# A mixture-of-experts layer in fp32: six landing slots for raw expert weights, x1 plus the gated shared result kept in DRAM, block results copied out of PSUM by ScalarE alone

### Which function is being tuned?

```python
def _moe(h, w_router, b_router, w_gate, w_up, w_down, ws_gate, ws_up, ws_down):
    ...                                   # 8 experts per token, gate_w = weights of the choices
    slot_tok, slot_w, blk_e = ...         # assignments sorted by expert, padded to blocks
    def step(acc, blk):
        tok, w, e = blk
        xb = h_pad[tok]
        hid = jax.nn.silu(xb @ w_gate[e]) * (xb @ w_up[e])
        return acc.at[tok].add((hid @ w_down[e]) * w[:, None]), None
    routed, _ = lax.scan(step, ...)
    shared = (jax.nn.silu(h @ ws_gate) * (h @ ws_up)) @ ws_down
    return shared + routed[:t]

x = x + gt1 * _merge(...)                 # x1 in the kernel
tokens = _modulate(x, g_norm2, sh2, sc2)
x = x + gt2 * _moe(tokens, ...)
return _rmsnorm(x, g_final)
```

### What was edited?

- The low parts move to memory of their own at 52 KB, so a raw slot becomes free when its low part has been formed: SyncE waits on `mlo_done` (with a new table row, `olders`), and the wait on TensorE moves to ScalarE, ahead of its write of the high part. SyncE loads all three pieces of a block's expert in one body, the down piece a block earlier than before.
- That memory held `x1` and the shared result. The shared result is now multiplied by `gt2` when it leaves PSUM and added to `x1`; the sum (2 MB) is stored to DRAM behind the first two experts' loads, VectorE waits for this store in its second block, and the sum is loaded again (`xsh`) in the last stage behind the second load of rows. The first term of each token's sum is a plain multiply.
- ScalarE copies both halves of a block's result; VectorE copies none.

```diff
--- before.py
+++ after.py
@@ -1197,6 +1197,8 @@
         h2_dram = dram("h2_dram", [SEQ, D])
+        x1_dram = dram("x1_dram", [SEQ, D])
+        x1f, x1_out = sem("x1_shared"), sem("x1_out")
         with nc.Block() as block:
@@ -1276,6 +1278,8 @@
         T_EXPERT, T_NEW, T_COUNT, T_FILLS, T_BEFORE, T_PLACE = range(6)
+        olders = at("olders", [1, P], 9.25, I32)
+        T_OLDER = 6
         blkcol = at("blkcol", [P, 8], 203.5)
@@ -1320,7 +1324,7 @@
         mhi = at("mhi", [P, 6, 2048], 104, R)
-        mlo = at("mlo", [P, 6, 2048], 152, R)
+        mlo = at("mlo", [P, 6, 2048], 52, R)
         wraw = at("wraw", [P, 6, 2048], 152)
@@ -1337,9 +1341,9 @@
-         gu_done, silud, mhidd, hT_t, hT_hid, hT_lod, dn_done, y_a, y_d, slot_done, xg_zero, place_free) = (sem(n) for n in (
+         gu_done, silud, mhidd, hT_t, hT_hid, hT_lod, dn_done, y_a, slot_done, xg_zero, place_free, raw_free) = (sem(n) for n in (
-             "ex_gate_up ex_silu ex_hid ex_hidT ex_hidT_hi ex_hidT_lo ex_down y_act y_dve slot_col ex_x_zero ex_place_free".split()))
+             "ex_gate_up ex_silu ex_hid ex_hidT ex_hidT_hi ex_hidT_lo ex_down y_act slot_col ex_x_zero ex_place_free ex_raw_free".split()))
@@ -1385,12 +1389,12 @@
                 with sp.If(new == place + 1):
-                    e, n, before = (look(sp, row, b, most) for row, most in ((T_EXPERT, NE - 1), (T_COUNT, NE), (T_BEFORE, NBLK)))
+                    e, n = (look(sp, row, b, most) for row, most in ((T_EXPERT, NE - 1), (T_COUNT, NE)))
                     s = 3 * place + pc
 
-                        sp.wait_ge((gu0_done, gu_done, dn_done)[pc], before)
-                        sp.sem_inc(place_free, 1)
+                        sp.wait_ge(mlo_done[pc], sp.value_load(olders[0:1, DS(b, 1)], min_val=0, max_val=NE))
+                        sp.sem_inc(raw_free, 1)
                     if pc < 2:
@@ -1429,9 +1433,10 @@
                 for u in range(2):
-                    load(sp, 0, u, 0, None, 0)
-                    load(sp, 0, u, 0, None, 1)
-                    load(sp, 0, u, 1, None, 2)
+                    for pc in range(3):
+                        load(sp, 0, u, 0, None, pc)
+                sp.wait_ge(x1f, 2 * TT)
+                sp.dma_start(x1_dram.rearrange("(t p) d -> p t d", p=P), x1[:, :, :]).then_inc(x1_out, 16)
 
@@ -1537,6 +1542,7 @@
                 dch(dve, dve.tensor_reduce(col(T_COUNT), isbegun[:, :], AX.X, ALU.add))
+                dve.tensor_scalar(col(T_OLDER), col(T_COUNT), 2.0, 0.0, ALU.subtract, ALU.max)
                 dve.tensor_scalar(col(T_BEFORE), late8[:, 1:2], 1.0, 0.0, ALU.subtract, ALU.max)
@@ -1547,6 +1553,7 @@
                 dch(dve, dve.tensor_copy(blktab[0:1, 0:4, :], PS[0:1, B_CT, :].rearrange("p (r b) -> p r b", r=4)))
+                dch(dve, dve.tensor_copy(olders[0:1, :], PS[0:1, B_RK, 2 * P:3 * P]))
                 dve.tensor_copy(blktab[0:1, 4:6, :], PS[0:1, B_RK, 0:2 * P].rearrange("p (r b) -> p r b", r=2)).then_inc(tab_done, 1)
@@ -1578,7 +1585,10 @@
                     t, h = divmod(tile["t"], 2)
-                    dve.tensor_copy(shacc[:, t, 512 * h:512 * h + 512], PS[:, tile["bank"], :]).then_inc(emptied["D"], 1)
+                    half_cols = slice(512 * h, 512 * h + 512)
+                    dve.tensor_tensor(shacc[:, t, half_cols], PS[:, tile["bank"], :], gt2[:, half_cols], ALU.mult).then_inc(emptied["D"], 1)
+                    dve.wait_ge(emptied["D"], tile["nth"])
+                    dve.tensor_tensor(x1[:, t, half_cols], x1[:, t, half_cols], shacc[:, t, half_cols], ALU.add).then_inc(x1f, 1)
 
@@ -1604,7 +1614,7 @@
                 pe.wait_ge(blk_done, 1)
-                for row in range(6):
+                for row in range(7):
                     mm = pe.matmul(PS[0:1, B_CT if row < 4 else B_RK, row % 4 * P:(row % 4 + 1) * P], blkcol[:, row:row + 1], ident[:, :],
@@ -1626,10 +1636,9 @@
                 def body(i, u, k):
-                    load(sp, i, u, 0, k, 0)
-                    load(sp, i, u, 0, k, 1)
-                    load(sp, i, u, 1, k, 2)
-                steps(sp, body, 1, first=2)
+                    for pc in range(3):
+                        load(sp, i, u, 0, k, pc)
+                steps(sp, body, 0, first=2)
 
@@ -1645,7 +1654,6 @@
                     pool.wait_ge(y_a, b + 1)
-                    pool.wait_ge(y_d, b + 1)
                     pool.sem_inc(idx_seen, 1)
@@ -1669,6 +1677,10 @@
                             s = 3 * place + pc
+                            n, before = look(act, T_COUNT, b, NE), look(act, T_BEFORE, b, NBLK)
+                            with act.If(n > 2):
+                                act.wait_ge((gu0_done, gu_done, dn_done)[pc], before)
+                                act.sem_inc(place_free, 1)
                             act.wait_ge(wland[s], look(act, T_FILLS, b, NE) * (32 if pc < 2 else 16))
@@ -1703,7 +1715,8 @@
                             act.wait_ge(y_out[par], sent(i, u, 3))
-                        act.activation(ysb[:, par, 0:512], PS[:, 4 + 2 * par, :], ACT.Copy).then_inc(y_a, 1)
+                        act.activation(ysb[:, par, 0:512], PS[:, 4 + 2 * par, :], ACT.Copy)
+                        act.activation(ysb[:, par, 512:], PS[:, 5 + 2 * par, :], ACT.Copy).then_inc(y_a, 1)
 
@@ -1751,18 +1764,11 @@
 
-                def result(i, u, k):
-                    b, par, there = block_of(i, u, 3, k)
-                    if there:
-                        dve.wait_ge(dn_done, b + 1)
-                        if some(b - 1):
-                            dve.wait_ge(y_out[par], sent(i, u, 3))
-                        dve.tensor_copy(ysb[:, par, 512:], PS[:, 5 + 2 * par, :]).then_inc(y_d, 1)
-
                 def body(i, u, k):
+                    if isinstance(i, int) and (i, u) == (0, 1):
+                        dve.wait_ge(x1_out, 16)
                     rows_lo(i, u, k)
                     hidden_lo(i, u, k)
-                    result(i, u, k)
                     lo(i, u, 0, k, 0)
@@ -1812,7 +1818,6 @@
                             pe.wait_ge(y_a, b - 1)
-                            pe.wait_ge(y_d, b - 1)
                         s = DS(place * 3 + 2, 1)
@@ -1839,6 +1844,8 @@
         diag = at("diag", [P, TT, len(PE_K), P], 36)
+        xsh = at("xsh", [P, TT, D], 68)
+        xsh_in = sem("xsh_in")
         y_in = [sem(f"rows_in{i}") for i in range(NYB)]
@@ -1860,6 +1867,8 @@
                         sp.dma_start(gfr[:, :], bass.AP(tensor=g_final.tensor, offset=0, ap=[[0, P], [1, D]])).then_inc(gf_in, 16)
+                    if n == 1:
+                        sp.dma_start(xsh[:, :, :], x1_dram.rearrange("(t p) d -> p t d", p=P)).then_inc(xsh_in, 16)
                 for t in range(TT):
@@ -1907,8 +1916,12 @@
                             dve.wait_ge(summed, n)
-                        dve.scalar_tensor_tensor(out=shacc[:, t, :], in0=yb[:, part % NYB, k % HK, :], scalar=wk[:, t, k:k + 1], in1=shacc[:, t, :],
-                                                 op0=ALU.mult, op1=ALU.add).then_inc(summed, 1)
+                        if m:
+                            dve.scalar_tensor_tensor(out=shacc[:, t, :], in0=yb[:, part % NYB, k % HK, :], scalar=wk[:, t, k:k + 1],
+                                                     in1=shacc[:, t, :], op0=ALU.mult, op1=ALU.add).then_inc(summed, 1)
+                        else:
+                            dve.tensor_scalar(shacc[:, t, :], yb[:, part % NYB, k % HK, :], wk[:, t, k:k + 1], None, ALU.mult)\
+                               .then_inc(summed, 1)
                         n += 1
@@ -1920,7 +1933,9 @@
                     dch(dve, dve.tensor_tensor(shacc[:, t, :], shacc[:, t, :], gt2[:, :], ALU.mult))
-                    dve.tensor_tensor(fin[:, t, :], x1[:, t, :], shacc[:, t, :], ALU.add).then_inc(x2d, 1)
+                    if t == 0:
+                        dve.wait_ge(xsh_in, 16)
+                    dve.tensor_tensor(fin[:, t, :], xsh[:, t, :], shacc[:, t, :], ALU.add).then_inc(x2d, 1)
                     if t == 0:
```

### Where does the old version spend its time?

The page is one execution under the profiler, slowest core; times in us unless marked ns, Lnnn a source line. Parts: engine busy times, 40 slices in busy tenths (PEclk is TensorE's granted clock), DMA queues, the critical chain, the costliest instruction groups (busy, mean ns, idle before and its releaser), DMA issues. The chain is left out here.

```text
span 1934.0 us, 32129 instructions
## 1 busy us (share of the span) xinstructions
PE 1678.4 (87%) x7764; PEld 1365.8 (71%) x7765; DVE 1109.2 (57%) x1314; ACT 824.8 (43%) x1023; POOL 360.0 (19%) x315
## 2 busy tenths in 40 slices
PE   4698999998999979999768899988889888899854
PEld 3587888876777868888556687777777777777631
DVE  3624882126984252333256666775676777567638
ACT  4223662128654222222121255665556566466510
POOL 1000000000000000000010224453344544334320
PEclk8798999999999989999888899999999999999877
DMA  8321102123233212222411557887788888767637
GB/s 300 105 66 32 39 20 71 65 66 131 88 110 112 87 66 87 99 97 88 162 59 53 185 190 241 295 290 252 238 277 274 270 303 279 251 236 241 235 124 288
DMA packets 124779, 312.85 MB, mean 162 GB/s; under 512 B 39282, under 2 KB 41594, under 8 KB 116900
## 3 DMA queue, kind: packets, MB, share of 16 engines
q1 hardware_dynamic: 104484, 276.56, 42.5%
q0 software_dynamic: 20224, 35.37, 5.2%
HBM read 309.75 MB, written 40.81 MB: 181 GB/s over the span
## 5 line engine op out<-in xcount | busy, mean ns | idle before, releaser
L1730 DVE TENSOR_TENSOR mlo<-wraw,mhi 128x2048 fp32r<-128x2048 f32 x156 | 355.4, 2291 | 159.9 <-ACT mhi L1673 158.6
L233 DVE TENSOR_TENSOR wlo<-raw,whi 128x2048 fp32r<-128x2048 f32 x75 | 171.4, 2289 | 338.6 <-ACT whi L225 338.5
L1673 ACT ACTIVATE mhi<-wraw 128x2048 fp32r<-128x2048 f32 x156 | 296.6, 1916 | 149.4 <-DMA wraw<-in_w_exp_up_dram 66.2
L225 ACT ACTIVATE whi<-raw 128x2048 fp32r<-128x2048 f32 x75 | 143.2, 1911 | 407.9 <-PE PS L240 396.5
L238 PE MATMUL PS<-mhi,xT_hi 128*128 x544 | 231.6, 426 | 56.6 <-issue 36.0
L239 PE MATMUL PS<-mhi,xT_lo 128*128 x544 | 224.2, 412 | 0.0
L240 PE MATMUL PS<-mlo,xT_hi 128*128 x544 | 224.1, 412 | 0.0
L1650 POOL DMA_INDIRECT y_dram<-ysb,slotcur x68 | 116.4, 1712 | 382.1 <-DVE ysb L1760 377.6
L238 PE MATMUL PS<-hT_hi,whi 128*128 128x512 f32 x416 | 164.0, 394 | 16.1 <-PEq L327 7.7
L238 PEld LDWEIGHTS PS<-mhi,xT_hi 128*128 128x128 f32 x544 | 109.9, 202 | 87.3 <-issue 65.3
L239 PE MATMUL PS<-hT_hi,wlo 128*128 128x512 f32 x416 | 163.3, 393 | 0.0
(11 more groups left out here) (355 smaller groups left out, 3104.5 us busy)
## 6 DMA issues: line engine op xcount, KB each, us to landing
wraw<-in_w_exp_gate_dram SPq DMA_DIRECT2D x104, 512.0 KB, 4.4
wraw<-in_w_exp_up_dram SPq DMA_DIRECT2D x104, 512.0 KB, 5.6
wraw<-in_w_exp_down_dram SPq DMA_DIRECT2D x52, 1024.0 KB, 5.3
raw<-in_w_in_dram SPq DMA_DIRECT2D x36, 1024.0 KB, 4.9
raw<-in_w_mod_dram SPq DMA_DIRECT2D x24, 1024.0 KB, 5.1
yb<-y_dram SPq DMA_DIRECT2D x8, 2048.0 KB, 9.7
raw<-in_w_branch_gla_dram SPq DMA_DIRECT2D x4, 1024.0 KB, 4.9
raw<-in_w_out_dram SPq DMA_DIRECT2D x4, 1024.0 KB, 5.0
```

The costliest lines, as they stand in the source:

```text
L225: act.activation(whi[:, i % NSPLIT], raw[:, i % NRAW], ACT.Copy).then_inc(hi_done, 1)
L233: dve.tensor_tensor(wlo[:, i % NSPLIT], raw[:, i % NRAW], whi[:, i % NSPLIT].bitcast(F), ALU.subtract)\
L1673: act.activation(mhi[:, s, :], wraw[:, s], ACT.Copy).then_inc(mhi_done[pc], 1)
L1730: dve.tensor_tensor(mlo[:, s, :], wraw[:, s, :], mhi[:, s, :].bitcast(F), ALU.subtract).then_inc(mlo_done[pc], 1)
```

### What were the times without the change?

| what | value |
|---|---|
| median time of 3 executions | 1927.1 us |
| the profiled execution: its time, its span | 1935.79 us, 1934.0 us |
| granted TensorE clock over the span | 0.936 of full speed |
| TensorE matmuls, busy | 1678.4 us (87%) |
| VectorE busy | 1109.2 us (57%) |
| ScalarE busy | 824.8 us (43%) |
| GpSimd busy | 360.0 us (19%) |
| bytes moved by DMA | 312.85 MB, mean 162 GB/s |
| raw expert weights: gate and up, 512 KB a load, from issue to landing | 4.4 and 5.6 us (median) |
| raw expert weights: down, 1024 KB a load | 5.3 us (median) |

### What happened to the run time?

Change in run time: +2.9%.

The changed kernel took 1983.86 us (median of 4, 1981.71 to 1986.44) against 1927.06 us before: 1.029 times as long, 95% interval 1.0261 to 1.0319. It is slower by about 57 us, far outside the range of 1866 to 1914.

The account below looks back on a forecast made before the run. The prediction took TensorE to set the expert stage's pace, held back by waits on VectorE, with ScalarE's waits for weights behind them. Its sum was 1927.1 - 32 - 10 + 2 + 4 = 1891 us, range 1866 to 1914.

Parts of the forecast that it names:

- What bounds the stage: Expert stage: TensorE, busy 88 to 91 of every 100 us, sets the pace; short waits on VectorE cost it 42.1 us.
- ScalarE's waits for landings would shrink because a slot is free earlier: Expert stage: loads start half a block or more earlier, attacking ScalarE's 114 us of waits for raw weights.
- The second copy on ScalarE would hardly reach TensorE: Block results: ScalarE gets 0.62 us x 68 = 42 us of work, but has idle time, so little reaches TensorE.
- 32 us from shorter waits and 10 us from the clock: Expert stage: three quarters of TensorE's 42.1 us of waits go, 32 us; a clock falling less often gives about 10 more.
- 2 us at the start for the store of `x1`, 4 us at the end: Costs: VectorE waits about 2 us for the store behind first weights; 2.1 MB loaded ahead of third results load, 4 us.
- The strongest way to the other side: Expert stage: DMA engines 74 to 76% busy make earlier issue useless, half the copy's 42 us lands: 1954 us; slower 0.10.

### Why was the prediction wrong?

The main cause of the slow-down is control work on ScalarE. To guard the high-part slots, the change gave ScalarE two look-ups in the table of blocks, a branch and a wait ahead of each of its 156 copies of raw weights. With these four lines taken out of the changed kernel it took 1916.2 us instead of 1983.9 us (0.9933 of the kernel before, interval 0.9907 to 0.9959); put alone into the kernel before they made it slower by 50 us (1.0257, 1.0223 to 1.0291). Both directions agree (about 69 us taken out, 50 us put in), and everything else of the change together is a gain of some 13 us.

- **What bounds the stage** (TensorE sets the pace, held back by short waits on VectorE, behind which ScalarE stands): borne out, and part of the loss is seen on this path: TensorE's wait for the hidden rows went from 23.2 to 36.6 us and that for the gathered rows' low part from 18.9 to 20.1 us in the changed kernel. These 14.6 us are not the whole of it; matmuls at a lower granted clock (0.929 against 0.936) took 16.7 us more.
- **ScalarE's waits for landings would shrink because a slot is free earlier**: the wait shrank, mostly not for this reason. 114 us became 29 us in the changed kernel, but the look-ups alone, put into the kernel before, made 49 us of them, and with the look-ups taken out of the changed kernel they were 58 us. In the kernel before SyncE had to wait over 0.3 us for a free slot in only 16 of 150 cases. How much of the fall to 58 us the slots gave, and how much the earlier order of the down loads, no run separates.
- **The step that failed**: the prediction put what the wait that moved to ScalarE costs at nothing, without a reason; its sum has no term for it. The wait itself never held ScalarE up (it began 0.04 us after the branch ahead of it and took 0.02 us), but it needs two numbers from the table, at 0.50 us of ScalarE's sequencer each. The prediction priced rows in which an engine computes or waits for a load, and of ScalarE's additions named the copy alone. The missing term is +50 us in the kernel before and about +69 us in the changed one.
- **The second copy on ScalarE would hardly reach TensorE**: right for the move from VectorE to ScalarE as a whole. Moved alone it gave 1.0009 times the time before (0.9986 to 1.0031); moved back in the changed kernel it gave no gain (1986.7 us).
- **32 us from shorter waits and 10 us from the clock**: not reached by this change even without the look-ups, and the split was wrong. Without them and after the costs at both ends the gain is some 13 us by the ratio where 36 were forecast. What held it back was SyncE: its own four look-ups for each piece keep two pieces' loads 4 us apart, 12 us for an expert, however early a slot is free. Halving the bytes gave 1910.7 us; sharing SyncE's look-ups among the three pieces gave 1894.9 us (0.9839, 0.9802 to 0.9876). That this lies near the 1891 us forecast is luck, since the sharing is an edit of its own. TensorE's wait for the hidden rows is then 4.1 us in place of 23.2 us; that for the gathered rows' low part stayed at 19.2 us, so the forecast that three quarters of both go was too much for that one. The clock granted over the span is 0.949 there against 0.936 before, and shorter matmuls make 26.7 of the 41.9 us between the two spans: more than the 10 us forecast, and more than the waits gave.
- **2 us at the start for the store of `x1`, 4 us at the end**: the first is not seen as such. VectorE's second block starts at 1099.70 us instead of 1097.01 us, but right behind the low split ahead of it; the idle time stands before the low splits of the first block and was ended by ScalarE's copies (3.32 and 0.31 us, against 1.30 us before). The second is right in size: the last stage is 3.3 us longer, with waits of 2.98, 1.99 and 2.59 us for loaded rows.
- **The strongest way to the other side** (loads stay late, half of the second copy lands on the path, 1954 us): wrong in its reasons. With half the bytes and a DMA share of 0.50 instead of 0.75 ScalarE still waited 49.6 us for landings, so busy DMA engines were not what made them late; and moving the copy cost nothing.

The profiled executions of the kernel before and of that without the look-ups differ by 23.6 us, the medians by 14.5 us; the medians are the measure. Not separated by a run: the look-ups from the branch and wait behind them. That rests on the trace, where those take 0.05 us against 1.0 us. Sharing SyncE's look-ups in the kernel before was not run either, so how much of the gain at 1895 us needs the six slots at all is open. What bounds the kernel at 1895 us was not tried.

### What carries over to other kernels?

A wait moved to another engine brings along whatever it takes to know what to wait for. In a loop driven by a table in SBUF count the look-ups on each engine, at about half a microsecond each here, and set their sum per iteration beside the engine's work, SyncE's too: three sets of four look-ups, and not the bytes, kept an expert's loads apart here. Before giving a queue more slots, read how often it waits for one. Read each entry once per iteration and use it for all pieces, and leave out a wait that the order of other waits already implies.

### What did the runs show of the hardware that was not expected?

- Register work shows only as gaps. The changed kernel has 5259 ScalarE instructions in its trace where 3659 stood before, but only 68 more busy ones. In the waits such gaps stand as "issue", or under the engine of a semaphore that is waited for in the gap, as the 71.9 us put down to TensorE in the kernel before with the look-ups added.
- A few look-ups are slow: single `TENSOR_LOAD` instructions on ScalarE and SyncE took far longer than the medians of 0.28 and 0.27 us. In the changed kernel 32 of ScalarE's 607 from 1120 to 1840 us took 0.7 to 1.8 us. Why is open.
- GpSimd's scatter issue depends on who copies the result. Tile view, the kernel before and the changed one (duration ns min/median/max):

```profile
L1650 POOL DMA_INDIRECT y_dram<-ysb,slotcur x68: 972/2208/2914, 1120.4 to 1866.2; - x68
```

```profile
L1658 POOL DMA_INDIRECT y_dram<-ysb,slotcur x68: 976/1016/1035, 1121.4 to 1908.8; - x68
```

  The median is 2.21 us in all three kernels in which VectorE copies the second half, and 1.01 to 1.02 us in the six others; the gather's issue goes the other way, from 1.04 to 2.12 us or more. When VectorE releases the scatter it goes straight into a low split with two operands in SBUF. The Trainium skill, "SBUF — State Buffer", section "SBUF: two separate sides", says that VectorE and GpSimd contend for one shared port pair, which one of them holds for a whole instruction. The durations agree with that, but no run isolates it, and the time did not hang on it: with the copies moved alone it stayed the same.
